# mLSTM keys and values of two heads in one unit of 512 columns, with the weight slots packed for it

## What was changed

Two slots that stand beside one another in the ring (places 2 and 3) hold the keys and values of two mLSTM heads, 4 blocks of the contracted dimension in each slot. A unit takes one token block for both heads with 512 columns: 24 units in place of 48. The other slots alternate between places 0 and 1. The phases are laid out anew, with MK units between the own-token slots, and the mLSTM output of head h-2 is made in phase h; heads 4 and 5 are both done in the last recurrence. The output weights get other places, and the order of the contracted blocks of the output projection changes. The splits of slots get other times, and VectorE's optional quarter of a split at level 6 is gone.

```diff
+PAIR_SPLIT_TICKS = 120
...
 PHASE = [
-    [(GK, 1), GZ[0], MZ[0], (MK, 0), MQ[0], MO[0]],
-    [(GK, 2), GZ[1], (GQ, 1), (MK, 1)],
-    [(GK, 3), MZ[1], (MK, 2), MQ[1], MO[1]],
-    [(GK, 4), (GQ, 2), (MK, 3), XZ[0], MQ[2]],
-    [(GK, 5), GZ[2], MZ[2], (MK, 4), MO[2]],
-    [XZ[1], (MK, 5)],
+    [(GK, 1), GZ[0], (MK, 0), (MK, 1), MZ[0], (MK, 2), (MK, 3), MQ[0]],
+    [(GK, 2), (GQ, 1), (MK, 4), (MK, 5), GZ[1], MO[0], (MK, 6), (MK, 7)],
+    [(GK, 3), MZ[1], (MK, 8), (MK, 9), MQ[1], (MK, 10), (MK, 11), XZ[0]],
+    [(GK, 4), (GQ, 2), (MK, 12), (MK, 13), MO[1], XZ[1], (MK, 14), (MK, 15)],
+    [(GK, 5), GZ[2], (MK, 16), (MK, 17), MZ[2], (MK, 18), (MK, 19), MQ[2]],
+    [MO[2], (MK, 20), (MK, 21), (MK, 22), (MK, 23)],
 ]
-SLOTS = BEFORE + [s for p in PHASE for s in p]
...
+SLOTS_AT = [(s, i % RING) for i, s in enumerate(BEFORE)] + [
+    ((GK, 1), 1), ((MK, 0), 2), ((MK, 1), 3), (GZ[0], 0), (MZ[0], 1), (MQ[0], 0), ((GK, 2), 1),
+    ((GQ, 1), 0), (GZ[1], 1), (MO[0], 0), ((GK, 3), 1), (MZ[1], 0), ((MK, 2), 2), ((MK, 3), 3),
+    (MQ[1], 1), (XZ[0], 0), ((GK, 4), 1),
+    ((GQ, 2), 0), (MO[1], 1), (XZ[1], 0), ((GK, 5), 1), (GZ[2], 0), ((MK, 4), 2), ((MK, 5), 3),
+    (MZ[2], 1), (MQ[2], 0), (MO[2], 1),
+]
+FIRST_OUT = len(SLOTS_AT)
...
+SLOTS_AT += [((WOUT, i), at) for i, at in enumerate((RING, 0, RING + 1, 1, RING + 2, 2, 3, RING + 3))]
+SLOTS = [s for s, _ in SLOTS_AT]
+ROOMS = 4
+PAIR = slice(2, 4)
...
-MIXED = list(range(GH, GH + 4)) + list(range(GH + MH, GH + MH + XH)) + list(range(GH - 1)) + [GH + 4, GH + 5, GH - 1]
+    return SLOTS_AT[slot][1]
+
+MIXED = [GH, GH + 1, GH + 2, 0] + list(range(GH + MH, GH + MH + XH)) + [1, 2, 3, 4, GH + 3, GH + 4, GH + 5, GH - 1]
 TURNS = [(0, 4), (4, 8), (8, 12), (12, 14), (14, 15), (15, 16)]
-UNITS_OF = {GATE: 2, KV: 2, GK: 4, GQ: 2, MK: NC, OWNP: 1, WOUT: 1}
+UNITS_OF = {GATE: 2, KV: 2, GK: 4, GQ: 2, MK: 1, OWNP: 1, WOUT: 1}
 PRODUCTS_OF = {GATE: 2 * KT, GQ: 2 * KT}
-TICKS = {GATE: 2, KV: 1, GK: 2, GQ: 1, MK: 1, OWNP: 1}
+TICKS = {GATE: 2, KV: 1, GK: 2, GQ: 1, MK: 2, OWNP: 1}
...
+def units_of(parts):
+
+    return [(slot_for(k, n), k, n // NC, n % NC) if k == MK else (slot_for(k, n), k, n, part)
+            for k, n in parts for part in range(UNITS_OF[k])]
...
+def free_after(slot):
+
+    if place_of(slot) >= RING:
+        return unit_of(MK, MH // 2 - 1, 2 * (place_of(slot) - RING) + 1) + 1
+    past = [s for s in range(slot) if place_of(s) == place_of(slot)]
+    return last_unit(past[-1]) if past else 0
...
-    units = {s: [i for i, u in enumerate(UNITS) if u[0] == s] for s in range(len(SLOTS))}
-    ahead = {}
-    for p in range(1, GH):
-        start = phase_units(p)[0]
-        ahead.update({UNITS[start][0] + i: ends[start - 7 + 2 * i] for i in range(AHEAD)})
+    starts = [phase_units(p)[0] for p in range(1, GH)]
     out, last = {}, 0
     for s in range(RING, FIRST_OUT):
-        final = (units[s] or [len(UNITS)])[0] - 1
-        came = ends[units[s - RING][-1]] + LOAD_TICKS if units[s - RING] else 0
-        needed = ends[final] - (HEAD_SPLIT_TICKS if s < len(BEFORE) else SPLIT_TICKS)
-        needed = min(needed, ahead.get(s, needed))
+        final = in_units(s)[0] - 1
+        came = ends[free_after(s) - 1] + LOAD_TICKS
+        needed = ends[final] - (HEAD_SPLIT_TICKS if s < len(BEFORE) else PAIR_SPLIT_TICKS if SLOTS[s][0] == MK else SPLIT_TICKS)
+        if any(free_after(s) < start <= final + 1 for start in starts):
+            needed = came
...
-                    fed = 7 * n + max(part - 1, 0)
+                    fed = 2 * (7 * n + max(part - 1, 0))
                     if fed:
                         act.wait_ge(S["m_fed"], fed)
-                    act.activation(kend[:, part % 2, :], ps[:, bank, 0:P], ACT.Copy, scale=wend[:, n, part:part + 1])
-                    act.activation(vx[:, part % 2, 0:P], ps[:, bank, P:2 * P], ACT.Copy, scale=rstd_tiles[:, part:part + 1])\
+                    both = ps[:, bank, :].rearrange("p (a n) -> p a n", a=2)
+                    for a in range(2):
+                        act.activation(kend[:, part % 2, a, :], both[:, a, 0:P], ACT.Copy, scale=wend[:, 2 * n + a, part:part + 1])
+                    act.activation(vx[:, part % 2, :, 0:P], both[:, :, P:2 * P], ACT.Copy, scale=rstd_tiles[:, part:part + 1])\
                         .then_inc(S["unit_out"], 1)
                 else:
                     if n:
-                        act.wait_ge(S["m_num"], n)
-                    act.activation(mkown[:, :], ps[:, bank, 0:P], ACT.Copy, scale=rstd_tiles[:, OWN:NC])
-                    act.activation(mvown[:, 0:P], ps[:, bank, P:2 * P], ACT.Copy, scale=txr[:, n:n + 1])\
-                        .then_inc(S["unit_out"], 1)
-                    act.wait_ge(S["m_fed"], 7 * (n + 1))
-                    act.activation(mstate[:, :], ps[:, 7, 0:P + 1], ACT.Copy).then_inc(S["m_state"], 1)
+                        act.wait_ge(S["m_num"], 2 * n)
+                    both = ps[:, bank, :].rearrange("p (a n) -> p a n", a=2)
+                    act.activation(mkown[:, :, :], both[:, :, 0:P], ACT.Copy, scale=rstd_tiles[:, OWN:NC])
+                    for a in range(2):
+                        ins = act.activation(mvown[:, a, 0:P], both[:, a, P:2 * P], ACT.Copy, scale=txr[:, 2 * n + a:2 * n + a + 1])
+                    ins.then_inc(S["unit_out"], 1)
+                    act.wait_ge(S["m_fed"], 14 * (n + 1))
+                    act.activation(mstate[:, :, :], ps[:, 7, 0:2 * (P + 1)].rearrange("p (a n) -> p a n", a=2), ACT.Copy)\
+                        .then_inc(S["m_state"], 1)
...
                     z_gate(h)
                     split_hi(LATE + 1)
-                    turned_hi(2)
+                    m_carried(MH - 2)
+                    m_first(MH - 1, ALL_UNITS)
                     split_hi(LATE + 2)
+                    m_square(MH - 2)
+                    m_carried(MH - 1)
                     split_hi(LATE + 3)
-                    m_first(h, ALL_UNITS)
+                    m_square(MH - 1)
...
             def last_steps(c):
 
                 if c == 0:
+                    m_norm(MH - 3)
+                if c == 1:
+                    m_pairs(MH - 2)
+                    turned_lo(2)
+                    m_start(MH - 1)
+                if c == 3:
+                    m_gate(MH - 2)
+                    m_pairs(MH - 1)
+                if c == 4:
+                    m_mean(MH - 2)
+                if c == 5:
                     m_norm(MH - 2)
-                if c == 1:
-                    m_start(MH - 1)
-                    turned_lo(2)
-                if c == 3:
-                    m_pairs(MH - 1)
-                    turned_lo(3)
-                if c == 5:
                     m_gate(MH - 1)
                 if c == 6:
                     m_mean(MH - 1)
                 if c == 7:
+                    turned_lo(3)
                     m_norm(MH - 1)
...
-                spare(cum, "b6", "t6", 1)
+                spare(cum, "b6", "t6", 0 if cum else 1)
...
+            pair_hi, pair_lo = (w[:, PAIR, :, :].rearrange("p a k n -> p (a k n)").rearrange("p (k n) -> p k n", k=KT)
+                                for w in (w_hi, w_lo))
...
-                pe.matmul(ps[:, 7, 0:P + 1], kend[:, part % 2, :], vx[:, part % 2, :], start=(part == 0),
-                          stop=(part == OWN - 1)).then_inc(S["m_fed"], 1)
+                for a in range(2):
+                    pe.matmul(ps[:, 7, a * (P + 1):(a + 1) * (P + 1)], kend[:, part % 2, a, :], vx[:, part % 2, a, :],
+                              start=(part == 0 and a == 0), stop=(part == OWN - 1 and a == 1), skip_group_check=True)\
+                        .then_inc(S["m_fed"], 1)
...
+                    elif kind == MK:
+                        k, term = divmod(j, TERMS)
+                        mm = pe.matmul(ps[:, bank, :], (xn_hi, xn_hi, xn_lo)[term][:, k, part * P:(part + 1) * P],
+                                       (pair_hi, pair_lo, pair_hi)[term][:, k, :], start=(j == 0), stop=(j == UNIT - 1))
...
-            IN_CHAIN = 4 * UNIT + 2 * UNIT
+            IN_CHAIN = 6 * UNIT - 6
...
+    def in_slot(kind, n):
+
+        if kind != MK:
+            return cut_slot(whole["w_in"], columns_of(kind, n))
+        pair = cut_slot(whole["w_in"], columns_of(MK, n // 2 * 2) + columns_of(MK, n // 2 * 2 + 1))
+        return pair[:, n % 2 * KT * WCOLS:(n % 2 + 1) * KT * WCOLS]
```

More of the change, by code:

```diff
@@ L144, in products, with slot_for, in_units @@
     return PRODUCTS_OF.get(kind, UNIT)
-def units_of(slots):
-    return [(s, k, n, part) for s, k, n in slots for part in range(UNITS_OF[k])]
+def slot_for(kind, n):
+    return SLOTS.index((kind, n // NC * 2 + 1 if kind == MK else n))
+def units_of(parts):
+    return [(slot_for(k, n), k, n // NC, n % NC) if k == MK else (slot_for(k, n), k, n, part)
+            for k, n in parts for part in range(UNITS_OF[k])]
 FIRST_SIX = [(0, GATE, 0, 0), (0, GATE, 0, 1), (1, GK, 0, 0), (1, GK, 0, 1), (1, GK, 0, 2), (1, GK, 0, 3)]
```

(118 more changed lines are left out.)

72 lines of the change are left out of this document (28 added, 44 removed).

## What the kernel has to compute

```python
hn = rms_norm(h_res, norm_g[layer])
proj = hn @ w_in[layer]
(g_q, g_k, g_v, g_a, g_b, g_z, m_q, m_k, m_v, m_i, m_f, m_o, m_z, x_q, x_z) = jnp.split(proj, split_idx, axis=-1)
...
mk = m_k.reshape(bsz, seq, MLSTM_HEADS, HEAD_DIM) * HEAD_DIM ** -0.5
mv = m_v.reshape(bsz, seq, MLSTM_HEADS, HEAD_DIM)
...
h_ml = mlstm_chunkwise(to_chunks(mq), to_chunks(mk), to_chunks(mv), gate_to_chunks(log_i), gate_to_chunks(log_f))
...
mixed = jnp.concatenate([o_gdn, h_ml, o_mem], axis=-1)
h_res = h_res + mixed @ w_out[layer]
return rms_norm(h_res, final_norm_g)
```

```python
c_st = s_old * c_st + s_loc * einsum('bhld,bhle->bhde', k_c, v_c)
```

## Where the time went without the edit

| | |
|---|---|
| Median of 3 runs | 549.01 us (546.98 to 549.15) |
| Profiled execution, its own time | 549.04 us |
| Its span, slowest core (all: 540.0 to 547.3 us) | 547.3 us |
| TensorE (PE) busy | 516.9 us, 94% |
| VectorE (DVE) busy | 393.0 us, 72% |
| ScalarE (ACT) busy | 318.0 us, 58% |
| Mean granted TensorE clock of that core | 0.996 |

### One profiled run, no edit

The page is one execution under the profiler, slowest core; times in us unless marked ns, Lnnn a source line. Parts: engine busy times, 40 slices in busy tenths (PEclk is TensorE's granted clock), DMA queues, the critical chain, the costliest instruction groups (busy, mean ns, idle before and its releaser), DMA issues.

```text
span 547.3 us, 11690 instructions; the slowest of 8 cores (540.0 to 547.3 us)
## 1 busy us (share of the span) xinstructions
PE 516.9 (94%) x4780; PEld 471.5 (86%) x4780; DVE 393.0 (72%) x967; ACT 318.0 (58%) x667; POOL 35.0 (6%) x58
## 2 busy tenths in 40 slices
PE   4999999999999998999999999999998999998895
PEld 2677989889998888998889988899987899997884
DVE  3989896487376895776565869657769757787784
ACT  4978974356395528734186662469442857574722
POOL 3011100000010001100010100001000101000001
PEclk9999989999999999999999999999999999999999
DMA  8962235606004342002220231400423300454701
GB/s 195 349 236 78 78 90 180 213 2 232 1 1 157 90 129 110 1 2 87 86 80 1 77 117 59 156 1 2 154 88 95 148 1 1 138 190 156 230 1 40
DMA packets 25574, 55.46 MB, mean 101 GB/s; under 512 B 13616, under 2 KB 18480, under 8 KB 20528
## 3 DMA queue, kind: packets, MB, share of 16 engines
q1 hardware_dynamic: 25376, 54.44, 30.6%
q10 hardware_dynamic: 144, 0.26, 0.1%
HBM read 53.39 MB, written 1.31 MB: 100 GB/s over the span
## 4 chain that ended last, share of the span: by engine, by line
PE 55%; DVE 17%; ACT 13%; DMA 8%; issue 5%; POOLq 0%; SPq 0%; POOL 0%; DVEq 0%
PE ps L1770 28%; PE ps L1764 10%; DVE w_lo L1140 3%; ACT w_hi L794 2%; ACT gu_hi L784 2%; DVE kc L1248 2%; DMA xn_raw<-in_w_out 2%; PE ps L2208 2%; DMA b_pairs<-cut 2%; PE ps L1785 2%; DMA w_raw<-in_w_in 2%; DMA w_raw<-in_w_mem_kv 1%; PE ps L2221 1%; PE ps L1839 1%; PE ps L1926 1%
## 5 line engine op out<-in xcount | busy, mean ns | idle before, releaser
L1770 PE MATMUL ps<-w_hi,xn 128*128 128x256 f32 x1024 | 211.8, 293 | 3.3 <-DVE w_lo L1140 1.8
L1770 PEld LDWEIGHTS ps<-w_hi,xn 128*128 128x128 f32 x1024 | 164.9, 190 | 5.5 <-DVE w_lo L1140 2.2
L1770 PE MATMUL ps<-w_lo,xn 128*128 128x256 f32 x512 | 148.3, 290 | 0.0
L1764 PE MATMUL ps<-xn,w_hi 128*128 128x512 f32 x384 | 122.0, 398 | 1.0 <-DVE w_lo L1140 1.0
L1140 DVE TENSOR_TENSOR w_lo<-w_raw,w_hi 128x512 fp32r<-128x512 f32 x156 | 101.6, 681 | 7.1 <-ACT w_hi L794 5.1
L1770 PEld LDWEIGHTS ps<-w_lo,xn 128*128 128x128 f32 x512 | 97.4, 190 | 0.4
L1764 PEld LDWEIGHTS ps<-xn,w_hi 128*128 128x128 f32 x384 | 71.5, 190 | 17.1 <-DVE w_lo L1140 1.9
L1764 PE MATMUL ps<-xn,w_lo 128*128 128x512 f32 x192 | 75.6, 394 | 0.0
L794 ACT ACTIVATE w_hi<-w_raw 128x2048 fp32r<-128x2048 f32 x38 | 72.1, 1915 | 4.3 <-DMA w_raw<-in_w_mem_kv 3.7
L1764 PEld LDWEIGHTS ps<-xn,w_lo 128*128 128x128 f32 x192 | 36.3, 189 | 7.5
L1700 DVE TENSOR_SCALAR zed<-ps,sm 128x128 f32<-128x128 f32 x48 | 16.8, 349 | 31.1 <-PE ps L2208 30.7
(11 more groups left out here) (356 smaller groups left out, 1019.1 us busy)
## 6 DMA issues: line engine op xcount, KB each, us to landing
w_raw<-in_w_in SPq DMA_DIRECT2D x30, 1024.0 KB, 6.0
w_raw<-in_w_mem_kv SPq DMA_DIRECT2D x4, 1024.0 KB, 10.7
w_raw<-in_w_out SPq DMA_DIRECT2D x4, 1024.0 KB, 6.6
xn_raw<-in_w_out SPq DMA_DIRECT2D x4, 1024.0 KB, 9.3
x_in<-in_xt SPq DMA_DIRECT2D x7, 512.0 KB, 11.7
w_raw<-in_w_in SPq DMA_DIRECT2D x2, 512.0 KB, 10.5
mem_raw<-in_mem_t SPq DMA_DIRECT2D x1, 1024.0 KB, 10.9
mem_tok<-in_mem SPq DMA_DIRECT2D x2, 512.0 KB, 18.0
```

The source lines that it names most:

```text
L1764: return pe.matmul(dst, (wh, wh, wl)[term][:, k, :], (xh, xl, xh)[term][:, k, :], start=(j == 0), stop=(j == UNIT - 1))
L1770: return pe.matmul(dst, (xh, xh, xl)[term][:, k, :], (wh, wl, wh)[term][:, k, :], start=(j == 0), stop=(j == UNIT - 1))
```

## Forecast, written ahead of the run

The prediction took TensorE to bound the kernel, busy 72.85 of 74.00 us in a steady stage. From 549.0 us it took 6.7 for wider units and added 1 for net waits: 543.3 us, range 539.5 to 548.5.

## Measured

Slower: a run takes 3.1% more time than it did.

The kernel became slower: 565.79 us (median of 4 runs, 563.82 to 566.93) against 548.78 us, a ratio of 1.0313 with a 95% interval of 1.0276 to 1.035. I had forecast 543.3 us.

The account below looks back on a forecast made before the run.

Parts of the forecast that it names:

- The width saves 6.7 us: Main loop, mLSTM keys and values: one 512-column unit takes 5.46 us against 5.74 for two of 256, 24 times.
- New waits cost 1 us net: Split weights on two ring places and the last recurrence: new waits against hidden ones removed, 1 us net loss.
- The way to the other side: Main loop: slots split late once or twice in five stages, some 11 us, ending near 553 us; slower chance 0.13.
- The last recurrence can take another head: Last recurrence: head 4's mLSTM output moves in, where TensorE works 10.20 of 13.00 us; within the 1 us net.

## Looking back

### Why the prediction was wrong

**The main cause.** TensorE waits for VectorE's work on split weights in the main loop, and falls to 1.2 GHz behind many of the longer of those waits. Its waits for low parts ahead of products of 256 columns rose from 1.8 to 15.1 us on the slowest core; after the change they all stand in the own-token units, which project only the core's own block of tokens. When the own-token units no longer needed low parts, the kernel took 554.3 us instead of 565.8. When VectorE besides emptied the last key bank before splitting the mLSTM pair, and split the pair's second slot later, it took 547.1 us. With the products made narrow again on top of that it took 550.7 us, where the kernel before, timed beside it, took 550.3 (a ratio of 1.0005, interval 0.9983 to 1.0026). Taken from the kernel before each time, late low parts of own-token slots cost 11.5 us and the eviction behind eight quarters of splits 8.6 us (7.2 by the plain times), and the width gives 3.6 back: 16.5 of the 17.0 us lost. What is left for the new phases, the paired feeds and the two heads at the end is, taken together, within the interval of the last ratio. These sums hold with the correction term of the own-token columns left out, and the two edits around the key bank were not run apart.

**The width saves 6.7 us, on the engine that sets the pace: right mechanism, the size too large.** The forecast set a unit of 512 columns at 0.28 us less than two of 256, in 24 places. Uninterrupted, such a unit took 5.50 us as foreseen (5.46), where two of 256 had taken 5.74. With hardly a wait for low parts left and no time at 1.2 GHz, wide products were worth 3.6 us (3.1 by the ratios, 4.1 by the mean span of the cores). In the changed kernel with its waits they were worth only 2.3 us, but the narrow version happened to lose 1.7 us a core less to the clock. Why 3.6 and not 6.7 stays open. The Trainium skill ("TensorE: Matmul & The Clock Gate", Back-to-back issue gap) gives N / 2.4 + 2.5 ns between matmuls of N columns, taken in isolation, at full clock; an estimate from it is that the pair becomes 2.5 ns cheaper as one. The trace has 229 ns from one product of 512 to the next (5.50 us for 24) and about 120 for one of 256 (2.87 for 24), so about 10 ns; there they differ, and the trace decides.

**New waits cost 1 us net: this is the step that failed.** They cost 12.0 us a core, from 19.4 to 31.4, and 7.5 us more through the clock. The waits for low parts from which I started, 1.8 us, were those of one line; over all lines there were 2.8. I had set 13.8 us for loading and splitting a slot against the two places left, and called it enough. The sum left out how the steps are placed. ScalarE may split only at the ends of units. With units of 24 wide products the split of a slot stands one unit ahead of its use: about 5.5 us, and longer with the recurrence's steps between. In it fall ScalarE's evictions, 1.9 us for each high part (3.71 us where two stand together), and VectorE's four quarters of 0.6 us, of which it takes one at each step of the recurrence and the rest only when TensorE is due. I read "VectorE is busy for 48 of 74 us" as room, but the room lies where the high part isn't ready. Letting ScalarE split two of the slots one unit sooner took the 2.24 us wait at 218 us away and brought 1.95 us of waiting elsewhere; giving VectorE its optional quarter at level 6 back took 3.1 us off, so that small part of the change also had a price, which I hadn't counted.

**The pair's splits were not in the sum at all.** TensorE needs the first slot of a pair at the start of its first unit and the second only at the middle of it. VectorE's plan had both ready for the start: it did all eight quarters, 4.86 us, ahead of emptying the DeltaNet head's last key bank, and TensorE stood for 1.9 us, in two phases. With the own-token waits away it stood there for 3.0 and 2.6 us on the slowest core.

**The way to the other side had the mechanism and about half the price.** The prediction's strongest rival was a slot that isn't split in time, with 11 us of waits and a time near 553 us, and being slower by over 0.5% had a chance of 0.13. The waits were of that size: 12.0 us more a core. What I left out is that the clock falls behind them. Half of the time at 1.2 GHz is 7.9 us a core after and 0.4 before, so 7.5 us more. With 3.6 us back for the width, that makes 15.9 of the 17.1 us by which the mean span of the cores grew; 1.2 us is not assigned. The Trainium skill ("TensorE: Matmul & The Clock Gate", HAM oscillation — how this bites in real kernels) describes a kernel whose TensorE is throttled anew after each wait for data and pays for the slow stretch on top of the wait. The trace agrees on what such a wait costs, with 5.76 of 8 us busy and a granted clock of 0.79 from 216 to 224 us. It doesn't agree on each wait: the wait of 2.2 us at 372 to 380 us was followed by 1.2 GHz on three of eight cores.

**The last recurrence can take another head: right.** From the first output product to the end it took 41.8 us with both heads in it, and 41.5 before. The wait of 1.7 us for the exponential is gone.

### What to carry to other kernels

Where one engine is 98% busy in a steady stage, a change that only shortens its work gains a few microseconds, while one that makes operands later loses the wait and the clock behind it; so price the feeding of that engine first, slot by slot: when the place comes free, behind which instruction the split stands, and when the operand is due. A coarser unit is also a coarser grid for every other engine whose work is placed at unit ends. When an in-order engine has both an eviction that frees a bank and a preparation due later, put the eviction first; here that was tried only together with a later split.

### What the runs showed of the hardware that was not expected

A wait of 2.24 us in a stream of matmuls was followed by a granted clock of 0.50, and the matmuls behind it ran at 1.2 GHz. The waits of 1.9 us for the eviction of a key bank (`raw`) in the changed kernel were followed by such drops on several cores as well. With own-token units on high parts, the key bank first and the pair's second slot later, TensorE stood for 1.3 us at most from 90 us on, and no core dropped. The length of a wait alone doesn't decide: of two waits of 2.2 us, one was followed by a drop on all eight cores and the other on three, and in the kernel before a wait of 1.8 us was followed by none. In the kernel after, half of the time at 1.2 GHz is between 3.4 and 10.2 us on a core, with 29 to 34 us of waits on each, so part of the spread between cores and between executions is in this.
